# Four merge-gate tiles of a hybrid backbone block, moved from the third stage into the RWKV chunk loops

### Which function is being tuned?

```python
def _merge(cr, branches, lp):
    gates = jax.nn.sigmoid(cr['merge'].astype(F32) + lp['b_merge'])     # (512 tokens, 4 * 1024)
    gates = gates.reshape(*gates.shape[:2], N_BRANCH, D_MODEL)
    mixed = sum(gates[:, :, i] * br for i, br in enumerate(branches))
    return mixed @ lp['w_out']
```

### What does the change do?

The loop of each head group now holds two more gate tiles, one in each of its two context chunks. The tile's eight products are dealt to five places of the chunk: one before the products that make U, one after them, three after the scores of the second direction, two between the first and the second step of the inverse (`lv_a`, `lv_b`), and one before its third (`lv_c`). They go to bank 2, which the context chunks leave unused. ScalarE empties the bank after its own work of the chunk. Stage 3 keeps six tiles where it had eight, and two where it had four; the two rotations now stand behind those two. One weight group more is loaded ahead of each loop.

```diff
-        late = merge[FILL * h:FILL * (h + 1)]
+        late = merge[EACH * h:EACH * h + FILL]
...
+        g.append(merge[EACH * h + FILL])
...
+    SHARE = (0, 1, 1, 3, 2, 1)
+
+    def gate_part(self, pe, g, i, point):
+
+        k = self.k
+        if i >= CCH or not self.SHARE[point]:
+            return
+        name, j = self.fill(g, 2 * FILL + i)
+        lo, hi = sum(self.SHARE[:point]), sum(self.SHARE[:point + 1])
+        if lo == 0:
+            k.await_weights(pe, name)
+            pe.wait_ge(k.sem("tile_free"), TILE0[name] + j)
+        for kt in range(lo, hi):
+            ins = pe.matmul(k.bank[2], k.slot(name)[:, kt, j * P:(j + 1) * P], k.hT[:, kt, CTX:TOK], start=(kt == 0),
+                            stop=(kt == KT - 1))
+            if kt == KT - 1:
+                ins.then_inc(k.sem("tile_done"), 1)
...
         if more:
             self.scores(pe, 0, it + 1)
+        self.gate_part(pe, g, i, 1)
...
             ins.then_inc(k.sem("u_done"), 1)
+        self.gate_part(pe, g, i, 2)
...
             self.outputs(pe, 0, g, i)
+        self.gate_part(pe, g, i, 3)
         if more:
             self.lv_a(pe, it + 1)
+        self.gate_part(pe, g, i, 4)
...
                 self.turn(pe, d, it + 1)
+            self.gate_part(pe, g, i, 5)
             self.lv_c(pe, it + 1)
...
                 self.chunk_scalar(act, NCH * g + i, i < NCH - 1)
+                if i < CCH:
+                    gate_out(k, act, *self.fill(g, 2 * FILL + i), bank=2)
...
-        for n in range(4 * FILL, 4 * FILL + 8):
+        for n in range(4 * EACH, 4 * EACH + 6):
...
-        for n in range(4 * FILL + 8, 4 * KT):
+        for n in range(4 * EACH + 6, 4 * KT):
             project(k, pe, "merge%d" % (n // 2), n % 2, False)
-            if n < 4 * FILL + 10:
-                self.rotate(pe, n - 4 * FILL - 8)
+            self.rotate(pe, n - 4 * EACH - 6)
```

More of the change, by code:

```diff
@@ L187, in weight_groups @@
         if name == "lg":
-            g += merge[2 * FILL:2 * FILL + 4]
-    g += merge[2 * FILL + 4:]
+            g += merge[2 * EACH:2 * EACH + 3]
+    g += merge[2 * EACH + 3:]
     for n in range(D // GW):
@@ L196 @@
 FILL = 5
+EACH = FILL + 1
 GROUPS = weight_groups()
@@ L449, in project, with gate_out @@
     last.then_inc(k.sem("tile_done"), 1)
-def gate_out(k, act, name, j):
+def gate_out(k, act, name, j, bank=None):
     n = int(name[5:])
@@ L460, in gate_out @@
         act.wait_ge(k.sem("gates_out%d" % (q % 2)), 16 * (q // 2))
+    lat = lat if bank is None else k.bank[bank]
     act.activation(k.stage[:, q % 2, :], lat, ACT.Sigmoid, bias=k.col("b_merge", b * KT + m)).then_inc(k.sem("tile_free"), 1)
@@ L477, in mix_count @@
 def mix_count(name, j):
-    return TILE0[name] + j - TILE0["lora0"] - (NADA + 2 * FILL if name[-1] == "1" and name[0] in "rkv" else 0)
+    return TILE0[name] + j - TILE0["lora0"] - (NADA + 2 * EACH if name[-1] == "1" and name[0] in "rkv" else 0)
 RAWW = 1 + CTX + 1 + LAT + 1
@@ L729, in fill @@
     def fill(self, g, n):
-        return "merge%d" % (FILL * g + n // 2), n % 2
+        return "merge%d" % (EACH * g + n // 2), n % 2
     def fill_tile(self, g, n):
@@ L931, in chunk_tensor @@
         if lat:
+            if i == CCH:
+                name, j = self.fill(g, 2 * FILL + 1)
+                pe.wait_ge(k.sem("tile_free"), TILE0[name] + j + 1)
             self.outputs(pe, 0, g, i)
+        self.gate_part(pe, g, i, 3)
         if more:
             self.lv_a(pe, it + 1)
+        self.gate_part(pe, g, i, 4)
         if lat:
```

### What did one profiled run look like?

How to read it: one execution, slowest core, us unless ns; L and a number is a source line. 1 busy time by engine, 2 the same in 40 slices (tenths; PEclk the granted TensorE clock), 3 DMA queues, 4 the chain that set the end, 5 groups by cost and what they waited for, 6 DMA issues and landing times.

```text
span 1958.0 us, 22956 instructions
## 1 busy us (share of the span) xinstructions
PE 1583.8 (81%) x9515; PEld 814.5 (42%) x9515; DVE 801.1 (41%) x1271; ACT 368.2 (19%) x689; POOL 213.5 (11%) x345
## 2 busy tenths in 40 slices
PE   5996885898876787999959997997587777877872
PEld 2553434754343663544645433466222222222220
DVE  1426692424676354697563354345311111111113
ACT  2003413312222331011554210001000000000001
POOL 0000102200011111595000002000000000000001
PEclk9998997998988898999989998998698998989897
DMA  9113248003124001223102127544399999999995
GB/s 325 62 44 92 92 160 272 3 28 108 54 81 136 2 13 54 65 70 117 50 22 100 48 81 252 168 153 182 149 427 429 428 427 429 428 429 426 430 429 196
DMA packets 148800, 365.17 MB, mean 186 GB/s; under 512 B 5531, under 2 KB 118525, under 8 KB 135277
## 3 DMA queue, kind: packets, MB, share of 16 engines
q1 hardware_dynamic: 135680, 320.26, 43.3%
q0 software_dynamic: 5648, 26.30, 3.6%
q10 hardware_dynamic: 7390, 17.43, 2.3%
HBM read 329.88 MB, written 34.10 MB: 186 GB/s over the span
## 4 chain that ended last, share of the span: by engine, by line
PE 60%; DMA 18%; DVE 9%; issue 6%; ACT 5%; SPq 1%; POOL 0%; POOLq 0%; ACTq 0%; DVEq 0%
PE bank L448 23%; DMA arena<-in_e_w 14%; PE bank L2330 8%; PE bank L2007 5%; PE bank L447 3%; PE bank L2024 3%; PE bank L776 2%; DMA mod_rows<-arena 2%; DVE arena L1231 1%; PE bank L2344 1%; DMA arena<-in_w_ada 1%; PE bank L808 1%; PE bank L1499 1%; PE bank L900 1%; PE bank L431 1%
## 5 line engine op out<-in xcount | busy, mean ns | idle before, releaser
L448 PE MATMUL bank<-arena 128*128 128x512 f32 x1136 | 520.3, 600 | 20.2 <-issue 15.2
L2330 PE MATMUL bank<-arena 128*64 128x512 f32 x1088 | 269.6, 654 | 75.7 <-DMA arena<-in_e_w 46.5
L448 PEld LDWEIGHTS bank<-arena 128*128 128x128 f32 x1136 | 218.0, 193 | 242.8 <-issue 236.2
L2330 PEld LDWEIGHTS bank<-arena 128*64 128x64 f32 x1088 | 83.2, 150 | 251.3 <-issue 190.5
L2384 DVE TENSOR_TENSOR arena<-arena,bank 128x512 f32<-128x512 f32 x17 | 17.5, 1027 | 320.3 <-PE bank L2330 320.3
L2344 PE MATMUL bank<-arena 128*64 128x512 f32 x544 | 123.9, 609 | 14.1 <-DVE arena L2387 14.1
L2007 PE MATMUL bank<-arena 128*128 128x512 f32 x256 | 116.5, 617 | 12.1 <-DVE arena L2111 7.6
L1231 DVE TENSOR_TENSOR arena<-bank,arena 128x256 f32<-128x256 f32 (+1 forms) x128 | 53.5, 482 | 124.5 <-PE bank L776 124.1
L1777 DVE SCALAR_TENSOR_TENSOR arena<-arena 128x512 f32<-128x512 f32 x90 | 102.8, 1142 | 3.2
L2355 ACT ACT_TABLE_LOAD x17 | 21.8, 1283 | 392.9 <-DVE arena L2392 368.4
L2007 PEld LDWEIGHTS bank<-arena 128*128 128x128 f32 x256 | 50.5, 198 | 77.6 <-issue 72.2
(11 more groups left out here) (410 smaller groups left out, 1909.6 us busy)
## 6 DMA issues: line engine op xcount, KB each, us to landing
arena<-in_e_w SPq DMA_DIRECT2D x102, 2048.0 KB, 18.5
arena<-in_w_ada SPq DMA_DIRECT2D x24, 1024.0 KB, 6.0
arena<-in_w_in SPq DMA_DIRECT2D x21, 1024.0 KB, 5.6
arena<-in_w_in SPq DMA_DIRECT2D x33, 512.0 KB, 5.2
expert_rows<-arena SPq DMA_DIRECT2D x1, 12288.0 KB, 42.0
expert_rows<-arena ACTq DMA_DIRECT2D x17, 512.0 KB, 11.4
gate_tiles<-arena ACTq DMA_DIRECT2D x32, 256.0 KB, 2.0
arena<-gate_tiles SPq DMA_DIRECT2D x8, 1024.0 KB, 8.1
```

Of the source, the lines that this page charges most:

```text
L448: last = pe.matmul(lat[:, 0:LAT], lhs, k.hT[:, kt, CTX:TOK], start=(kt == 0), stop=(kt == KT - 1))
L2330: ins = pe.matmul(bank[2 + w][half(u), :], self.xT[:, kt, half(u)], k.we[name][u][:, kt, :], start=(kt == 0), stop=(kt == KT - 1))
```

### What were the times without the change?

| what | value |
|---|---|
| time, median of 3 runs | 1961.02 us (1955.45 to 1963.51) |
| the profiled execution | 1960.2 us, span 1958.0 us |
| busy: TensorE, VectorE, ScalarE, GpSimd | 81%, 41%, 19%, 11% |
| first context chunks of the two loops | begin near 305 us and near 622 us |
| granted TensorE clock, 310 to 318 us / 318 to 324 us / 324 to 338 us | 1.00 / 0.62 / 0.92 |
| granted clock, 905 to 925 us, TensorE busy 20.00 of 20 us | 1.00 |
| granted clock, 1050 to 1116 us, TensorE busy 66.00 of 66 us | 0.97 |

### What did the forecast say?

TensorE was taken to set the pace where tiles leave, and a chain of products, copies and masks where they arrive. 20.1 us gained less about 11 us loop cost gave 9 us: 1952 us, range 1941 to 1963 us.

### Faster or slower?

Change in run time: -0.49%.

| | before | after |
|---|---|---|
| time, median of 20 runs | 1959.09 us | 1950.62 us |
| span of the profiled execution | 1958.0 us | 1949.0 us |
| ratio of the times | | 0.9951, 95% interval 0.9942 to 0.9961 |

The kernel became 0.49% faster, which is 9.6 us of 1959 (1959.09 x 0.0049). The two medians alone differ by 8.5 us, and the spans of the two profiled executions by 9.0 us.

The account below looks back on a forecast made before the run.

Parts of the forecast that it names:

- What the two places in stage 3 would give: Stage 3, ahead of the RG-LRU gates and the attention: TensorE then waits for VectorE; 9.7 and 10.4 us gained.
- What stage 3 would keep: Stage 3: of 27.8 us of work leaving, 20.1 us come back as gain.
- What the loops would cost: Both loops: shares cost 3.1 us a context chunk, 12.4 us in all; net loop cost about 11 us.
- the clock's share: Loops: the clock that fell to 0.62 at 318 us may stay up with holes filled; 3 us back.
- ScalarE's part: Loops: sigmoid, its store and one table load per loop cost perhaps 1.6 us more.
- The way to the slower side: Loops: last three shares at half clock, 28 us lost, about 1969 us; chance of slower by over 0.5% 0.10.

### Why was the prediction right, and where it was not?

The forecast was 1952 us, nine less than before; 1950.62 us was measured, 0.49% below the kernel before. The total was right, but by luck: the gain in stage 3 was put 6.7 us too high (20.1 us, measured 13.4) and the cost of the loops 8.3 us too high (11 us, measured 2.7), and the two misses cancelled. The mechanism of the waits was right; what the change does to the clock was sized wrongly in one place and left out in the other.

**The main cause of the gain.** Four gate tiles of 6.95 us each left a stretch in which TensorE set the pace, and came back in the two RWKV loops, where it was idle for about a quarter of the time (busy 82 of 109 us in each). Stage 3 and the stretch behind it, up to the gates' arrival in stage 4, became 13.4 us shorter (492.65 to 479.22 us), the two loops 2.7 us longer (218.00 to 220.71 us). The loops took the tiles that cheaply because their context chunks then ran at full clock, which gave about 9 us back. The other stretches, with no changed product in them, differ by 1.7 us between the two traces, which makes the 9.0 us between their spans.

**What the two places in stage 3 would give: the waits were right.** Two tiles left each place. The forecast said that TensorE would then wait for VectorE, which was busy with the convolution ahead of the RG-LRU's gates (from 911.3 to 915.5 us, 4.2 us) and with the rotary work ahead of the attention (3.5 us), and so gain 9.7 and 10.4 us instead of twice 13.9. The trace shows waits of 4.00 and 3.46 us. From the loops' end to the first gate products the time fell by 9.7 us. From the second rotation's start to the first attention product it fell from 15.54 us (1100.77 to 1116.31) to 5.35 us (1098.02 to 1103.37), 10.2 us.

**What stage 3 would keep: the step that failed was to count 20.1 us as the net gain.** 13.4 us were measured. The forecast priced the two waits and put what they do to the clock behind them at nothing. The products behind each new wait ran in part at half clock (1.2 GHz where full is 2.4): the granted clock was 0.63 over the first gate products and 0.58 over the first attention products, where it had been 1.00. It was also 0.51, for 3.50 us, behind a wait of 2.5 us at the attention's end, which the kernel before had too and came out of at 1.00. The gate products took 1.6 us longer than before (4.2 us instead of 2.6), the first attention products 2.6 us (6.49 instead of 3.89) and the first four instructions at the attention's end 1.7 us (3.66 instead of 1.99). That is 5.9 of the missing 6.7 us. With eight spare products put into the two new waits, all three groups ran at 1.00, and the kernel took 1941.32 us beside 1962.11 us for the kernel before in the same series. That is a ratio of 0.9901 (0.9875 to 0.9926) where the change alone has 0.9951 (0.9942 to 0.9961). So half clock cost the change 4.2 us in the two groups right behind the new waits, and 1.6 us more at the attention's end, against the same groups with the waits filled. The 1.6 us are less sure: that wait was itself not changed, and only one of the five kernels, each profiled once, came out of it at half clock. By the times of the kernels, filling the waits gave 0.5%, 9.8 us, with 0.2 to 0.8% possible by the two intervals. What makes up more than the 5.8 us is open. The Trainium skill, in "TensorE: Matmul & The Clock Gate", section "Loop structure matters more than you think", says that the loop nest decides whether matmuls stay at full clock. The trace agrees in this, that the order of the work decided it here: the same gate products were granted 0.63 behind an empty wait of 4.00 us and 1.00 behind one filled with spare products.

**What the loops would cost: the step that failed was the size of the clock's share.** Each loop has two context chunks, and each of these took the eight products of one tile, in five shares. The forecast had 3.1 us per context chunk and 12.4 us in all, 1.6 us for ScalarE, and 3 us back from the clock, which no row of the trace before sized; 11 us net. 2.7 us were measured. The price of the shares by themselves was near. In the first context chunk the way from the first scores to the inverse's first step grew from 7.28 to 9.23 us, as the two shares at U took 2.0 us and the three products in the hole nothing. The way from the first step to the second grew from 1.67 to 2.30 us, and the last share took 0.96 us: 3.5 us together, some 14 us for four chunks. But the four chunks grew by only 5.2 us in all, from 78.27 to 83.45 us. So the return was not 3 but about 9 us. It came behind the hole, where the other products now ran at full clock: from the inverse's second step to the next scores, without the last share, the first context chunk took 9.59 us before and 7.41 us after, 2.2 us less. In the two context chunks of the first loop, from scores to scores, the granted clock was 0.82 and 0.83 before and 1.00 after:

```profile
310.69:329.23 18.54, 12.08 (x264) 0.82 1.02 336
329.23:349.76 20.53, 13.70 (x264) 0.83 0.11 34
```

And after, the same chunks:

```profile
311.45:331.35 19.90, 17.37 (x281) 1.00 1.03 341
331.35:353.17 21.82, 19.11 (x280) 1.00 0.23 77
```

TensorE is busy some 5.3 us longer in each context chunk, and the chunk takes 1.3 us longer. The second latent chunk of the same loop, to which nothing was added, went from 19.15 us at 0.91 to 17.59 us at 1.00, another 1.6 us less. In the second loop the same chunk took 19.15 us before and 19.10 us after, so this part is not dependable. Neither are 0.8 us by which the loops became shorter ahead of their first context chunk, where nothing was added. With three spare products in the largest hole of each context chunk as the only edit, the four chunks became 2.3 us shorter than before, at a granted clock of 0.90 to 0.91 instead of 0.82 to 0.83, and the kernel took 1957.73 us beside 1962.11 us, ratio 0.9978 (0.9958 to 0.9997): filling the hole pays by itself. With all eight spare products and nothing taken out of stage 3 it took 1962.76 us, ratio 1.0013 (0.9997 to 1.0029): the loop side is nearly free.

**ScalarE's part: 1.6 us forecast, nothing measured.** The timeline of ScalarE after the change, around the first gate tile's sigmoid (line 464):

```profile
328.53 0.67 ACT L464 ACTIVATE arena<-bank,arena 128x512 f32<-128x512 f32 x1
329.23 0.35 ACTq L466 DMA_DIRECT2D gate_tiles<-arena  x1
329.63 0.66 ACT L1119 ACTIVATE arena<-bank 128x256 f32<-128x256 f32 x2 [0.43 <-ACT arena L464]
```

There is no table load, and the copies that follow come so soon that TensorE's next wait for ScalarE is 0.96 us, as before. With spare products in place of the gate tiles, so without the sigmoid and the store, the four context chunks took 83.46 us, and with them 83.45 us. "ScalarE: Activation LUTs" of the Trainium skill, section "Table sets: the hidden batching unit", says that cheap functions such as copy are in every set. By that rule a table load was not to be expected, since ScalarE's last other function ahead of the loop is the sigmoid of an earlier gate tile. The trace agrees.

**The way to the slower side did not come.** By it, the clock would have been at half where the last three of the five shares stand, each product would have cost 1.7 us there, and the kernel would have taken about 1969 us. The granted clock was 1.00 over all four context chunks instead, and 0.82 to 0.83 before: the products themselves held it up.

### What carries over to other kernels?

When work moves from a stretch where TensorE sets the pace into holes of another, price three things: the move itself, the holes filled, where the clock may rise for all that follows, and the waits opened at the old place, where it may fall. Here the filled holes gave about 9 us back, and half clock right behind the two new waits took about 4 us, against a net change of 9.6 us. A wait on TensorE that cannot be removed may be worth filling with products whose result nobody reads: eight of them in waits of 4.0 and 3.5 us, 7 us of work without a use, took off another 0.5%.

### What did the runs show of the hardware?

- Work that nobody needs made the kernel faster, by 4.3 us (three products in each of four chunks; 0.6 to 8.2 us) and by some 10 us (eight products in two waits; an estimated 4 to 15 us).
- Filling one wait also changed the clock behind a later one that was itself unchanged: behind the wait of 2.52 us at the attention's end the first four instructions took 3.66 us after the change and 1.98 us with the earlier waits filled (1.99 us before the change). Why that wait was passed at full clock in four of the five kernels (it was also 1.98 us in both kernels with spare products in the loops) and at half in one stays open, as each was profiled once.
- The stretch between the loops, in which no kernel has a changed product, took 208.2 to 211.1 us in the five profiles. A difference of under 3 us in such a stretch of one trace proves little by itself. The context chunks repeat: with eight products in each, the first took 19.90 to 19.91 us and the second 21.82 to 21.83 us in both loops of three kernels.
